# Out-of-range indices for gathered rows of weight 0.0, and a separate buffer for the dot products

## What was changed

Each head after the first writes its gates first and then its indices, to which 16384 is added where the gate equals 0.0. The gathers carry a bound of 16383 and don't raise an error beyond it. The products of the dot go to a buffer of their own of 1024 values per partition, so that the u half is left as it was; each dot waits for the one before it. The scratch of the top keys is packed more tightly.

```diff
-            dve.tensor_copy(self.idx[:, t, mine], self.expert).then_inc(self.head_ready, 1)
+            if g == 0:
+                dve.tensor_copy(self.idx[:, t, mine], self.expert).then_inc(self.head_ready, 1)
+                dve.tensor_scalar(self.gates[:, t, mine], self.near, self.den[:, :], None, ALU.mult).then_inc(self.head_ready, 1)
+                return
             dve.tensor_scalar(self.gates[:, t, mine], self.near, self.den[:, :], None, ALU.mult).then_inc(self.head_ready, 1)
+            dve.wait_ge(self.head_ready, 2 * g + 1)
+            do(dve.tensor_scalar(self.beyond, self.gates[:, t, mine], 0.0, float(N_KEYS * N_KEYS), ALU.is_equal, ALU.mult))
+            settled()
+            dve.tensor_tensor(self.idx[:, t, mine], self.expert, self.beyond, ALU.add).then_inc(self.head_ready, 1)
...
-        scratch = core.sb("topk_scratch", [P, 4, S], ctx=st)
+        scratch = core.sb("topk_scratch", [P, 5 * TOPK * TOPK + 12 * TOPK], ctx=st)
...
+        products = core.sb("dot_products", [P, D], ctx=st)
...
                     pool.indirect_dma_start(rows[j], None, core.dram["uv"],
-                                            bass.IndirectOffsetOnAxis(idx[:, t, column:column + 1], 0)).then_inc(arrived[j], 16)
+                                            bass.IndirectOffsetOnAxis(idx[:, t, column:column + 1], 0),
+                                            bounds_check=N_KEYS * N_KEYS - 1, oob_is_err=False).then_inc(arrived[j], 16)
...
+                    if n >= 1:
+                        dve.wait_ge(dotted, n)
                     u = rows[slot_of(n)][:, 0:D]
-                    dve.scalar_tensor_tensor(out=u, in0=u, scalar=1.0, in1=hN[:, t % 2, :], op0=ALU.mult, op1=ALU.mult,
+                    dve.scalar_tensor_tensor(out=products[:, :], in0=u, scalar=1.0, in1=hN[:, t % 2, :], op0=ALU.mult, op1=ALU.mult,
                                              accum_out=dot[:, j:j + 1]).then_inc(dotted, 1)
```

More of the change, by code:

```diff
@@ L2233, in __init__ @@
         self.steps = 0
[L2234 to L2237, removed]
+        pairs, small_at = TOPK * TOPK, 5 * TOPK * TOPK
+        self.rest = scratch[:, 0:pairs].rearrange("p (a n) -> p a n", a=2)
+        self.cand, self.cand_rest = scratch[:, pairs:2 * pairs], scratch[:, 2 * pairs:3 * pairs]
+        self.pick = scratch[:, 3 * pairs:5 * pairs].rearrange("p (k a) -> p k a", a=TOPK)
+        small = lambda i: scratch[:, small_at + 2 * TOPK * i:small_at + 2 * TOPK * (i + 1)].rearrange("p (a k) -> p a k", a=2)
         self.val, self.atf, self.partf, self.key = [small(i) for i in range(4)]
-        self.best, self.expert, self.near = [scratch[:, 3, i * TOPK:(i + 1) * TOPK] for i in (8, 9, 10)]
+        self.best, self.expert, self.near, self.beyond = [scratch[:, small_at + i * TOPK:small_at + (i + 1) * TOPK] for i in (8, 9, 10, 11)]
         self.at = core.sb("topk_at", [P, 2, TOPK], U32, ctx=st)
```

## The program it belongs to

```python
# x: 512 tokens, D = 1024; 8 heads; 128 keys per half; top 16; table of 128 * 128 = 16384 experts
q = (x @ w_query).reshape(T, 8, 256)
s1 = einsum('thd,nd->thn', q[..., :128], sub_keys1)
s2 = einsum('thd,nd->thn', q[..., 128:], sub_keys2)
v1, i1 = lax.top_k(s1, 16); v2, i2 = lax.top_k(s2, 16)
top_s, top_p = lax.top_k(v1[..., :, None] + v2[..., None, :], 16)      # sorted, largest first
e_idx = i1[top_p // 16] * 128 + i2[top_p % 16]
gate = jax.nn.softmax(top_s, axis=-1)
u = jnp.take(expert_u, e_idx); vv = jnp.take(expert_v, e_idx)          # 128 rows of each per token
y = einsum('ce,ced->cd', gate * gelu(einsum('cd,ced->ce', x, u)), vv)
```

## The kernel as it stood

| | |
|---|---|
| time, median of 3 | 2545.87 us (2544.13 to 2545.89) |
| span of the profiled execution | 2544.9 us (its own time is that of its span) |
| busy PE / DVE / ACT / POOL | 86% / 63% / 45% / 39% |
| gathers of the table, L2515 | 512, the first at 551.2 us, the last at 1845.2 us |
| DMA queue q0 (software_dynamic) | 87552 packets, 545.34 MB, 52.2% of 16 engines' span |
| moved from and to HBM | 821.23 MB read, 18.88 MB written |

### One profiled run, no edit

One profiled execution on the slowest core, in us unless ns is written; L12 is line 12 of the kernel. 1 busy time (PEld: TensorE's weight loads), 2 busy tenths in 40 slices (PEclk: granted clock), 3 DMA queues, 4 the chain that ended last, 5 costly groups with the idle time before them and its releaser, 6 DMA issues. The chain is left out here.

```text
span 2544.9 us, 40706 instructions
## 1 busy us (share of the span) xinstructions
PE 2177.7 (86%) x14238; PEld 1181.0 (46%) x14238; DVE 1596.9 (63%) x3733; ACT 1155.4 (45%) x2885; POOL 989.1 (39%) x692
## 2 busy tenths in 40 slices
PE   7997799789889987777777777877889997899998
PEld 5774688564444422222222222322258755643335
DVE  7786777458777676666766667666558886510002
ACT  4537454445444444443444444344355335334344
POOL 0000121124444466667666676657700400133332
PEclk9999899999999999999999999999999997999999
DMA  8842100449999999999999999999957412499995
GB/s 339 310 162 78 40 21 21 160 160 399 419 413 417 411 421 421 421 421 421 421 421 414 420 416 414 411 420 415 419 200 255 151 36 84 189 349 383 360 360 201
DMA packets 152333, 775.70 MB, mean 305 GB/s; under 512 B 25905, under 2 KB 43969, under 8 KB 68674
## 3 DMA queue, kind: packets, MB, share of 16 engines
q0 software_dynamic: 87552, 545.34, 52.2%
q1 hardware_dynamic: 63570, 225.47, 23.8%
q10 hardware_dynamic: 1008, 2.29, 0.2%
HBM read 821.23 MB, written 18.88 MB: 330 GB/s over the span
## 5 line engine op out<-in xcount | busy, mean ns | idle before, releaser
L2859 PE MATMUL bank<-expert_rows,diagonals 128*128 128x512 f32 x1604 | 784.9, 615 | 187.9 <-ACT diagonals L2690 186.2
L2515 POOL DMA_INDIRECT expert_rows<-in_uv,expert_idx x426 | 660.5, 1550 | 421.8 <-issue 158.6
L2572 DVE SCALAR_TENSOR_TENSOR expert_rows<-expert_rows,h_rows 128x1024 f32<-128x1024 f32 x426 | 522.0, 1225 | 318.1 <-DMA expert_rows<-in_uv,expert_idx 288.6
L2859 PEld LDWEIGHTS bank<-expert_rows,diagonals 128*128 128x128 f32 x1604 | 278.8, 190 | 650.3 <-ACT diagonals L2690 429.7
L2680 ACT ACTIVATE expert_act<-expert_dot 128x1 f32<-128x1 f32 x512 | 103.7, 203 | 673.0 <-DVE expert_rows L2572 553.4
L2690 ACT ACTIVATE diagonals<-ident,expert_weight 128x128 f32<-128x128 f32 x512 | 205.4, 401 | 16.8
L2859 PE MATMUL bank<-weight_slots,diagonals 128*128 128x512 f32 x344 | 169.8, 620 | 47.5 <-ACT diagonals L2690 47.5
L2515 POOL DMA_INDIRECT weight_slots<-in_uv,expert_idx x86 | 135.8, 1580 | 76.9 <-PE bank L2859 41.2
L4343 DVE TENSOR_TENSOR hidden<-hidden,bank 128x256 f32<-128x256 f32 x24 | 10.1, 422 | 241.3 <-ACT hidden L4200 241.3
L2686 ACT ACTIVATE expert_weight<-expert_act,expert_gate 128x1 f32<-128x1 f32 x512 | 150.8, 294 | 17.0 <-ACT expert_act L2680 0.3
L2572 DVE SCALAR_TENSOR_TENSOR weight_slots<-weight_slots,h_rows 128x1024 f32<-128x1024 f32 x86 | 105.5, 1226 | 70.1 <-DMA weight_slots<-in_uv,expert_idx 62.6
(11 more groups left out here) (656 smaller groups left out, 3810.7 us busy)
## 6 DMA issues: line engine op xcount, KB each, us to landing
expert_w<-in_experts SPq DMA_DIRECT2D x55, 1024.0 KB
expert_w_more<-in_experts SPq DMA_DIRECT2D x41, 1024.0 KB, 10.6
x<-in_ada_rows SPq DMA_DIRECT2D x32, 512.0 KB, 4.6
weight_slots<-in_w_in SPq DMA_DIRECT2D x8, 1536.0 KB, 9.5
mod_rows<-in_ada_rows SPq DMA_DIRECT2D x11, 1024.0 KB, 6.4
mixed<-in_ada_rows SPq DMA_DIRECT2D x10, 1024.0 KB, 5.0
weight_slots<-in_w_in SPq DMA_DIRECT2D x4, 2048.0 KB, 10.1
weight_slots<-in_att_bias SPq DMA_DIRECT2D x8, 1024.0 KB, 6.9
```

The lines of the kernel that those rows point to most:

```text
L2515: pool.indirect_dma_start(rows[j], None, core.dram["uv"], bass.IndirectOffsetOnAxis(idx[:, t, column:column + 1], 0)).then_inc(arrived[j], 16)
L2572: dve.scalar_tensor_tensor(out=u, in0=u, scalar=1.0, in1=hN[:, t % 2, :], op0=ALU.mult, op1=ALU.mult, accum_out=dot[:, j:j + 1]).then_inc( ...
L2859: mm = pe.matmul(bank[2 * (t % 2) + half][:, :], diag[:, j, :], rows[slot_of(n)][:, D + half * S:D + half * S + S], start=column == 0, sto ...
```

## A guess before measuring

The DMA engines were taken to bound the table's gathers: 10% of 1280 us saves 128 us, some 8 go back to TensorE, and 2546 - 120 is 2426 us. It predicted 2425 us, within 2340 to 2500.

## Timing with the edit

The edit saved 1.2% of the run time.

| | before | after |
|---|---|---|
| time, median | 2545.66 us | 2516.11 us (2515.54 to 2517.87) |
| ratio | | 0.9884 (0.987 to 0.9898), 29.6 us less |
| span of the profiled execution | 2544.9 us | 2514.1 us |
| q0's bytes over the whole span | 545.34 MB | 523.01 MB |
| first and last gather of the table | 551.2, 1845.2 us | 550.8, 1815.8 us |

The kernel is 1.2% faster; 120 us had been forecast and 30 came. The whole difference lies between the first and the last gather: the stretch shrank by 29 us, and what follows is as long as it was, within 2 us.

A forecast was written before the change was run, and what follows sets the result against it.

The forecast's parts named there:

- What bounds the stage: Between 551 and 1845 us the DMA engines set the pace, busy 1.01 at 421 GB/s, 2.53 us per gather.
- A row beyond the table costs almost nothing: In the table's gathers, a skipped row is nearly free; 96 bounded expert gathers' empty packets took 8 us at most.
- The additions hide: VectorE's extra operation of 0.19 us in 31 heads and the waits fit into VectorE's idle time.
- That makes about 14% zeros: Of the weights, about 14% are 0.0, most in a head's last columns; estimated from the reference's spreads, in no trace.
- The estimate of the gap: In a head's scores, spread 80 per half, the 16th best pair lies some 1.0 spreads under the best, widely scattered.
- The engine with the fewest zeros decides: Each DMA engine serves some partitions only, so the one with fewest zeros sets the gain: about 10%.
- The sum: 512 gathers at 2.5 us are 1280 us; 10% is 128 us, some 8 given back, so 120 us less.
- 8 us were given back to a limit of TensorE: In the first stretch and the late columns TensorE holds the pace, which takes some 8 us off the 128.
- TensorE's limit: Fewer bytes help until TensorE limits, some 2.0 us a gather; from 540 to 840 us it needs 2.30 of 2.61.
- The slower outcome: Weights stay above 0.0, all rows fetched, VectorE's additions exposed: 31 heads at 0.3 us, about 2555 us; chance of slower 0.04.

## Afterwards

### Why the prediction was wrong

The kernel became 29.6 us faster (2545.66 to 2516.11 us, 0.9884), and the forecast was 120 us, 2425 us. The direction was right, the size four times too large, and the measured time lay outside the range of 2340 to 2500 us.

**What bounds the stage: right.** The DMA engines set the pace between the first and the last gather (421 GB/s, busy share 1.01, 2.53 us per gather of 1 MB), and the time gained was gained there: the stretch shrank by 29 us. With nearly every row left out the whole kernel took 2216.01 us in one run, 330 us less.

**A row beyond the table costs almost nothing: right.** It makes a packet of 4 bytes that takes 9 ns instead of 312. With 2720 rows left out, evenly over 16 groups of partitions instead of where the weights were 0.0, the kernel became 46 us faster, of the 51 that their bytes are worth.

**The additions hide: right.** With everything of the change kept and no row left out the kernel took 2547.23 us, ratio 1.0003 (0.9994 to 1.0013).

**"That makes about 14% zeros": wrong, and the step that failed.** The prediction took a weight for 0.0 from about 87 below the best score on, and put the 16th best pair of a head some 80 below the best. 2727 rows were left out, 22.33 MB, 4.2%. Two errors of nearly a factor of 2 each met in it. The estimate of the gap was too wide: in the reference's scores (spread 76 and 81) the median gap between the best and the 16th pair is 66, and with the cutoff at 87.3 they put 7.6% of the gates below it, 4970, not 14%.
**The engine with the fewest zeros decides: right, and the loss was somewhat larger than it was given.** This is the main cause of what the change made of its bytes. 2720 rows taken from two engines' partitions alone gave 2546.61 us, nothing; the same number, one row per engine and gather, gave 2499.21 us, 46 us less. The real zeros lie between. The partitions of these two runs were chosen by this: an engine serves four neighbouring partitions and the four that lie 32 above them. Counted so, the reference's zeros are, in the first 128 tokens, between 13 and 96 an engine, with a mean of 39. Over the whole stage the engine with the fewest has 118; times 0.302 us that is 36 us. With the 7, later 9, buffers as the only slack between engines the count gave 34 us, and 30 came. For two other limits the same count was made before the runs. With rows left out where the weight was at or below the smallest normal number it gave 66 us, and 60 came; with 1e-33 as the limit it gave 117 us, and 110 came. What takes the remaining tenth is open, and for the real zeros the cause rests on this count, as the traces don't name the engine of a packet. The prediction took 10% for 14%, a loss of 2 in 7; the change lost 21 of its 51 us, 2 in 5, and with the limit at 1e-33 (13.9% of the rows left out) the loss was 61 of 171, 5 in 14.

**The sum, had the share been right.** With 13.9% of the rows left out (those whose weight was at or below 1e-33) the kernel took 2436.34 us, 110 us less, against 120 forecast for 14%. The rest of the sum was thus sound within 10 us, in part by luck, as two of its terms were off in opposite ways. The uneven shares took 61 us where the sum has 51 (from 14% to 10% of 1280 us). And 8 us were given back to a limit of TensorE of 2.0 us a gather, its busy time while it waited for rows; with no rows to wait for, a gather took 1.75 us, and no run shows the 8. In the early stretch TensorE's limit was about as predicted (2.30 us a gather said, 2.37 measured there with nearly every row left out).

**The slower outcome** (all weights above 0.0, about 2555 us) stood on additions that cost 10 us when exposed. The run with nothing left out (2547.23 us) is that case, and they cost nothing measurable.

The main cause of the outcome, then: the gain goes by the bytes that the least relieved engine is spared. 4.2% of the rows had weights of exactly 0.0, not 14%, and of their 51 us 30 arrived, since, by the count, they fall unevenly on the partitions of the 16 engines. Of the 90 us by which the forecast missed, nearly all is the share of zeros: at 4.2%, with the loss of 2 in 7 assumed, the same sum (1280 us x 4.2% x 5/7, less some 2 for TensorE) gives 36 us.

### What to carry to other kernels

Count what a data-dependent skip skips before you price it: from the inputs at hand, with the test that the chip makes. "Equal to 0.0" is not "too small to matter": moving the limit from 0.0 to the smallest normal number doubled the gain, from 30 to 60 us. Then divide the work left out by DMA engine, that is, here, by the groups of eight partitions that waited for each other, and take the fewest, not the mean: with all the skipped rows on two engines' partitions, nothing was gained.

### What the runs showed of the hardware

- A gather's row beyond its bound still makes a packet: 87552 in the queue in every run, 4 bytes and 7 to 9 ns instead of 8192 bytes and 312 ns. With all but the first 16 gathers empty, the waits for DMA from 940 to 1340 us came to 1.9 us, and a gather took 1.75 us.
- The same bytes can be worth 46 us or nothing: 16 rows left out of a gather, one per engine, against 8 from each of two engines (2499.21 and 2546.61 us, 523.07 MB in both).
- A busy share of 1.00 does not prove that the DMA engines are moving data at their best. In the change it stayed at 1.01 from 940 to 1340 us while the rate fell from 421 to 412 GB/s, and at 1.00 with 399 GB/s at the limit of 1e-33. In that last run the mean 8 KB packet between 551 and 1800 us took 327 ns instead of 317 before (321 in the change), at a median of 311: a few packets became long, 1859 over 400 ns instead of 541. What an engine does during a long one is open. The rate in GB/s, read beside the number of gathers in the window, tells more.
- The profile page's figure of bytes read from HBM was 821.23 MB in all eight kernels, also where the DMA engines moved 255.90 MB in all instead of 775.70. It doesn't follow what indirect gathers really fetch; the bytes of the queue do.
- By the counts of rows, weights below the smallest normal float32 are kept by ScalarE's exp and VectorE's product here, and a comparison with 0.0 tells them from 0.0: 2727 rows left out against 4970 with the limit at 1.175e-38.
